# A hybrid decoder step: the head loop's sigmoids as exp(-ln(1+exp(-x))) on ScalarE, and the SiLU product one channel group later

## The diff under test

ScalarE now does the whole sigmoid: three passes in place (exp(-x), ln(1+.), exp(-.)) instead of one, each waiting for the one before, for the three SiLUs of a head (24 in all) and for the five gate blocks (40 in all). VectorE drops its add and reciprocal in both places and keeps the product. In the convolution, VectorE multiplies group g by its sigmoid after it has convolved group g + 1. ScalarE no longer waits for `s_rows_done` before a gate block, and its last pass writes `gates` directly.

```diff
--- before.py
+++ after.py
@@ -762,7 +762,7 @@
             act.activation(scal[:, 4, 0:NP, :], tmp[:, 200:232].rearrange("p (n h) -> p n h", n=NP), ACT.Exp).then_inc(s_g_ready, 1)
             act.activation(scal[0:TS, 4, NP, :], tmp[0:TS, 232:240], ACT.Exp).then_inc(s_g_ready, 1)
 
-            KCH = 3 + NT + 2
+            KCH = 3 + NT + 2 + 2 * 3 + 2 * NT
             with act.Fori(0, H) as h:
                 ch.loop(h, KCH)
                 act.wait_ge(s_cst_ps, 1 + h + 1)
@@ -783,16 +783,19 @@
                                            ACT.Copy, scale=HD ** -0.5).then_inc(s_raw_done, 1)
                     if g < 3:
                         act.wait_ge(s_conv_done, h * 3 + (g + 1))
-                        act.activation(ex[:, g, :], co[:, g, :], ACT.Exp, scale=-1.0).then_inc(s_exp_co, 1)
+                        step(act.activation(ex[:, g, :], co[:, g, :], ACT.Exp, scale=-1.0))
+                        step(act.activation(ex[:, g, :], ex[:, g, :], ACT.Ln, bias=1.0))
+                        act.activation(ex[:, g, :], ex[:, g, :], ACT.Exp, scale=-1.0).then_inc(s_exp_co, 1)
                 act.wait_ge(s_co_done, h * 3 + 2)
                 act.activation(ex[:, 0:2, :], co[:, 0:2, :], ACT.Square).then_inc(s_sq_done, 1)
 
                 def gate_exp(n):
                     R = rows_of[n]
                     act.wait_ge(s_rows_ps, 1 + h * NT + (n + 1))
-                    if n >= 2:
-                        act.wait_ge(s_rows_done, 1 + h * NT + (n - 1))
-                    act.activation(sig[0:R, n % 2, :, :], PB[5 + n % 2][0:R, 0:3 * P].rearrange("p (g k) -> p g k", g=3), ACT.Exp, scale=-1.0).then_inc(s_rows_exp, 1)
+                    sg = sig[0:R, n % 2, :, :]
+                    step(act.activation(sg, PB[5 + n % 2][0:R, 0:3 * P].rearrange("p (g k) -> p g k", g=3), ACT.Exp, scale=-1.0))
+                    step(act.activation(sg, sg, ACT.Ln, bias=1.0))
+                    act.activation(gates[0:R, n, :, :], sg, ACT.Exp, scale=-1.0).then_inc(s_rows_exp, 1)
 
                 gate_exp(0)
                 act.wait_ge(s_D_ps, h + 1)
@@ -1495,7 +1498,7 @@
             step(tt(scal[:, 2, :, :], scal[:, 0, :, :], scal[:, 3, :, :], ALU.mult))
             dve.wait_ge(s_bias_in, 48)
             dve.wait_ge(s_slots_moved, 16)
-            KD = 91
+            KD = 91 - 2 * 3 - 2 * NT
             with dve.Fori(0, H) as h:
                 ch.loop(h, KD)
 
@@ -1511,6 +1514,10 @@
                     ch.inc(cp(rawS[:, g, :, 0:3], cst[:, g, 0:24].rearrange("p (b s) -> p b s", b=B)))
                 dve.wait_ge(s_dve_own, ch.value())
                 cs_ = lambda g: co[:, g, TP:T].rearrange("p (b l) -> p b l", b=B)
+                def silu_mul(g):
+                    dve.wait_ge(s_exp_co, h * 3 + (g + 1))
+                    tt(co[:, g, :], co[:, g, :], ex[:, g, :], ALU.mult).then_inc(s_co_done, 1)
+
                 for g in range(3):
 
                     dve.wait_ge(s_raw_done, h * 7 + (4 if g == 0 else 4 + g))
@@ -1527,18 +1534,14 @@
                             ch.inc(cp(ct[:, k, 0:3], rawP[:, k, TP:TP + 3]))
                         step(cp(ct[:, :, 3:27].rearrange("p g (b l) -> p g b l", b=B), rawS[:, :, :, L:L + 3]))
                         dve.sem_inc(s_ct_ready, 1)
-                    dve.wait_ge(s_exp_co, h * 3 + (g + 1))
-                    step(ts(ex[:, g, :], ex[:, g, :], 1.0, None, ALU.add))
-                    step(dve.reciprocal(ex[:, g, :], ex[:, g, :]))
-                    tt(co[:, g, :], co[:, g, :], ex[:, g, :], ALU.mult).then_inc(s_co_done, 1)
+                    if g:
+                        silu_mul(g - 1)
+                silu_mul(2)
 
                 def gate_mul(n):
                     R = rows_of[n]
                     dve.wait_ge(s_rows_exp, h * NT + (n + 1))
                     b = PB[5 + n % 2]
-                    s = sig[0:R, n % 2, :, :]
-                    step(ts(s, s, 1.0, None, ALU.add))
-                    step(dve.reciprocal(gates[0:R, n, :, :], s))
                     tt(gates[0:R, n, 0, :], gates[0:R, n, 0, :], b[0:R, 0:P], ALU.mult).then_inc(s_rows_done, 1)
 
                 gate_mul(0)
```

## The program it belongs to

```python
proj = h @ w_in          # q/k/v/z/beta/alpha, attention q/k/v, gate_a, gate_b
out = full[:, 0:L] * w[0]
for i in range(1, DN_CONV):                 # DN_CONV = 4
    out = out + full[:, i:i + L] * w[i]
qkv = jax.nn.silu(out)                      # q, k, v of 8 heads of 128
q, k = l2norm(q) * DN_DK ** -0.5, l2norm(k)
o, s = gated_delta(q, k, v, beta, g, s0)    # chunked WY form
o = rmsnorm(o, norm_w) * jax.nn.silu(z)
mixed = jax.nn.sigmoid(gate_a) * o_a + jax.nn.sigmoid(gate_b) * o_b
x = x + mixed @ w_out
x = x + hier_moe(rmsnorm(x, norm_ffn_w), ...)   # 64 experts, top 2
```

## The kernel as it stood

| | |
|---|---|
| time, median of 3 runs | 1897.67 us (1886.64 to 1900.22) |
| the profiled execution's span | 1881.6 us |
| setup, 0 to 90 us | TensorE busy 90.00 us |
| head loop, 90 to 1050 us | TensorE busy 894.99, VectorE 585.12, ScalarE 219.52, GpSimd 118.55 us; granted clock 0.95 |
| mixer's tail, 1050 to 1145 us | TensorE busy 84.93 us |
| experts, 1145 us to the end | TensorE busy 482.49 us, DMA engines 0.91 busy |
| VectorE's reciprocals in the head loop | L1541 x40, 102.0 us (2551 ns each); L1532 x24, 85.3 us (3555 ns each) |

### Profiler output for the unedited kernel

How to read it: one execution, slowest core, us unless ns; L and a number is a source line. 1 busy time by engine, 2 the same in 40 slices (tenths; PEclk the granted TensorE clock), 3 DMA queues, 4 the chain that set the end, 5 groups by cost and what they waited for, 6 DMA issues and landing times.

```text
span 1881.6 us, 20925 instructions
## 1 busy us (share of the span) xinstructions
PE 1518.6 (81%) x6916; PEld 871.1 (46%) x6916; DVE 811.0 (43%) x1700; ACT 331.7 (18%) x887; POOL 199.7 (11%) x301
## 2 busy tenths in 40 slices
PE   6699998999989999899999798276777767777681
PEld 5356657567575675755757553232222222222220
DVE  1156475564755647656466323522121221212124
ACT  3012223122221222212222211010011100101002
POOL 1201111011110111001110100210000000000002
PEclk9899999899998999989999699588888888888886
DMA  7921011120110301103012230469999999999994
GB/s 155 247 58 35 24 46 35 46 56 24 46 33 24 79 24 46 33 24 80 24 23 100 74 118 23 137 245 375 381 372 383 373 378 378 373 382 372 381 356 176
DMA packets 245054, 307.66 MB, mean 164 GB/s; under 512 B 19708, under 2 KB 223446, under 8 KB 236438
## 3 DMA queue, kind: packets, MB, share of 16 engines
q1 hardware_dynamic: 231622, 263.06, 43.3%
q0 software_dynamic: 8800, 27.52, 4.1%
q10 hardware_dynamic: 4608, 16.78, 2.2%
HBM read 273.50 MB, written 34.83 MB: 164 GB/s over the span
## 4 chain that ended last, share of the span: by engine, by line
PE 57%; SPq 24%; DVE 6%; DMA 5%; issue 4%; ACT 3%; POOL 0%; ACTq 0%; DVEq 0%; POOLq 0%
PE PB L1049 13%; SPq L521 13%; PE PB L1066 11%; SPq L520 6%; PE PB L1072 5%; SPq L524 4%; DMA arena<-in_w_up 4%; PE PB L1327 4%; PE PB L1055 4%; PE PB L1383 3%; PE PB L1183 1%; PE PB L1155 1%; PE PB L1403 1%; DVE arena L1541 1%; PE PB L1012 1%
## 5 line engine op out<-in xcount | busy, mean ns | idle before, releaser
L1383 PE MATMUL PB<-arena 128*64 128x512 f32 x1024 | 284.9, 708 | 164.0 <-DMA arena<-in_w_up 160.1
L1049 PE MATMUL PB<-arena 128*128 128x512 f32 x512 | 252.0, 655 | 0.0
L1383 PEld LDWEIGHTS PB<-arena 128*64 128x64 f32 x1024 | 80.1, 162 | 343.0 <-DMA arena<-in_w_up 179.0
L1066 PE MATMUL PB<-arena 128*128 128x384 f32 (+1 forms) x640 | 213.6, 487 | 0.0
L1867 DVE TENSOR_SCALAR arena<-arena 128x256 f32<-128x256 f32 x32 | 9.4, 294 | 447.6 <-ACT arena L928 447.6
L1049 PEld LDWEIGHTS PB<-arena 128*128 128x128 f32 x512 | 107.2, 213 | 132.5 <-issue 132.1
L1072 PE MATMUL PB<-arena 128*128 128x128 f32 x1280 | 160.4, 281 | 2.4 <-ACT arena L815 2.4
L877 ACT ACTIVATE arena<-PB 128x512 f32<-128x512 f32 (+3 forms) x116 | 60.0, 521 | 547.0 <-PE PB L1391 319.3
L1072 PEld LDWEIGHTS PB<-arena 128*128 128x128 f32 x1280 | 152.5, 195 | 7.3 <-ACT arena L815 3.2
L1066 PEld LDWEIGHTS PB<-arena 128*128 128x128 f32 (+1 forms) x640 | 109.0, 174 | 88.2 <-issue 29.0
L1403 PE MATMUL PB<-arena 128*64 128x512 f32 x512 | 116.9, 598 | 1.1 <-ACT arena L877 1.1
(11 more groups left out here) (396 smaller groups left out, 1790.3 us busy)
## 6 DMA issues: line engine op xcount, KB each, us to landing
arena<-in_w_gate SPq DMA_DIRECT2D x64, 1024.0 KB, 13.6
arena<-in_w_up SPq DMA_DIRECT2D x64, 1024.0 KB, 14.4
arena<-in_w_down SPq DMA_DIRECT2D x64, 1024.0 KB, 13.3
arena<-in_w_in SPq DMA_DIRECT2D x56, 512.0 KB, 5.5
ye_d<-arena ACTq DMA_DIRECT2D x32, 512.0 KB, 8.2
ye_d<-mixed SPq DMA_DIRECT2D x2, 2048.0 KB, 15.7
Sb<-in_state_dn SPq DMA_DIRECT2D x8, 512.0 KB, 4.0
out<-Sb POOLq DMA_DIRECT2D x8, 512.0 KB, 3.9
```

Of the source, the lines that this page charges most:

```text
L1049: last = mm(PB[g][:, :], wch[:, c, g, :], hT[:, c, 0:TP], start=c == 0, stop=c == KC - 1)
L1066: last = mm(PB[5 + n % 2][0:R, 0:3 * P], hT[:, c, n * P:n * P + R], wrow[:, c, :, :].rearrange("p g k -> p (g k)"), start=c == 0, stop=c = ...
L1383: last = mm(gu_bank[a][half[k], :], xT[:, a, c, half[k]], wgu[a][:, k, c, :], start=c == 0, stop=c == KC - 1)
```

## On the chip

Change in run time: +0.76%.

The changed kernel took 1903.08 us (median; 1899.73 to 1906.97), the kernel before 1887.35 us (1882.70 to 1900.22) in the same session: a ratio of 1.0076, 95% interval 1.0052 to 1.0100, some 16 us. The profiled executions span 1905.1 and 1881.6 us, with a mean granted clock (the share of its full speed that TensorE was allowed) of 0.875 and 0.889.

A forecast was written before the change was run, and what follows sets the result against it. TensorE was taken to set the head loop's pace (busy 895 of 960 us), with the experts DMA bound and unchanged. Per head +1.0 + 1.0 - 2.08, about -0.1 us, -1 us over 8 heads, gave 1897 us, between 1885 and 1908.

The forecast's parts named there:

- Three dependent passes: Gate blocks on ScalarE: about 1.4 us instead of one 0.46 us pass, so the instruction behind starts about 1.0 us later.
- TensorE's waits ahead of the norm matmuls and of the sample chain: Waits at L1092 (0.7 us) and L1194 (1.5 us), behind gate blocks 1 and 4: each grows by 1.0 us per head.
- the third of 2.08: Wait at L1202: VectorE ready 1.9 us earlier, TensorE arrives 1.0 later, so 2.08 us per head vanishes, no more gained.
- The SiLU reciprocals: Convolution: the 24 reciprocals, 85 us of VectorE, win nothing when moved, because VectorE has slack there.
- the clock's term: TensorE's clock over the heads: no change counted in the sum; a gain would make the end faster.
- a gain from an emptier VectorE: Way to a faster end: TensorE's clock or GpSimd gains; no row showed a sign; faster by over 1% had 0.12.
- The forecast's way to slower: Gate blocks: three passes cost 1.5 us more than one, two waits grow by 3.0 against 2.08, 7 us over heads, 1905.

## Afterwards

### Why the prediction was wrong: the waits came as forecast, and the clock, taken as fixed, fell

**The time.** Forecast was 1897 us, no change that can be told; measured were 1903.08 against 1887.35 us, 0.76% slower beyond the interval. The forecast was 1 us taken off 1897.67, the median of three runs of the kernel before; set against the median of eight, the same step gives 1886. That 1897 comes nearer to the measured time is luck.

**The main cause is TensorE's granted clock.** TensorE runs at either of two speeds, full or half. In seven heads of the profiled executions the time at half clock rose from 84.7 to 137.4 us, by 52.7. These heads became 23.5 us longer, of which 1 us is idle time of TensorE; the rest is the same matmuls run slower (805.9 us busy instead of 783.4). In all eight executions of the changed kernel the mean granted clock of the whole run was 0.875 to 0.879; in 35 executions of the kernel before it was 0.883 to 0.891. The same sum holds for every kernel tried: length less waits less that of the kernel before, over the added half-clock time, gives 0.41 to 0.48 us lost per us at half clock. (Changed kernel: 861.0 - 31.1 = 829.9, before 837.5 - 30.0 = 807.5, 22.4 us for 52.7. The kernel with its waits filled is counted with the unfilled ones.) An estimate from the medians of all executions agrees: by clock and time the changed kernel spent 464 us at half clock in the whole run and the kernel before 426, and 15 us for these 38 is 0.40.

**Why the clock fell is shown for one place and open for the other.** Behind the wait ahead of the small chain for the sample tokens, which grew from 1.5 to 2.6 us, 24 matmuls took up to 5.14 us instead of 2.84 in five of eight heads, and 10.1 us were lost in seven. Given useless matmuls in its two grown waits, and with no dependence shortened, the changed kernel fell from 1903.1 to 1892.1 us, and these 24 matmuls took 2.84 us in all eight heads. At the head's start, where no wait changed, the four projections lost another 12.9 us, and filling the waits gave none of that back (293.3 us against 291.6, before 278.7).

The Trainium skill, "TensorE: Matmul & The Clock Gate", section "What's actually happening", says that the array's clock passes either all or half of its pulses, by how busy the engine has lately been. The trace agrees on the two levels: 1.00 in a 2 us wait, 0.50 behind it, 5.14 instead of 2.84 us. By the profile's busy time, though, TensorE was fully busy where the clock fell at the head's start, in the middle of 64 matmuls of 128x32.

**Three dependent passes start the instruction behind them on ScalarE 1.0 us later: right.** It was 1.11 us.

**TensorE's waits ahead of the norm matmuls and of the sample chain grow by 1.0 us each, the third of 2.08, inside that chain, vanishes, in sum -0.1 us a head: right to about 0.1 us in each term.** They grew by 1.1 and 1.1, the third went from 2.08 to 0, and the sum came to +0.15 us a head instead of -0.1.

**The SiLU reciprocals win nothing: right.** With them alone moved to ScalarE the kernel took 1885.5 against 1886.7 us.

**The step that failed is that the waits sum to the time, with the clock's term put at nothing.** The prediction put 2.08 us won on the same scale as 2 x 1.0 us lost, and looked for the clock only as a gain from an emptier VectorE, of which it saw no sign. The sign was on the page before: a granted clock of 0.95 in the head loop means some 96 us at half clock already (an estimate, 2 x 0.05 x 960), and that share can grow. It grew by 52.7 us in seven heads, which cost 22.4 us where the waits cost 1. The matmuls between two moved waits need not run at the speed they had. With only the last of the five gate blocks on ScalarE, TensorE waits 3.3 us a head instead of 4.3, and the kernel took 1901.7 against 1886.4 us. With only the second gate block there the waits grew by 1.1 us a head, 9 us in the run, and the kernel took 22 us more.

**The forecast's way to slower was another.** It had dearer passes, 1905 us. The time came near, and the cause wasn't that: passes of 0.46, 0.52 and 0.52 us follow each other 0.03 to 0.04 us apart.

**What stays open.** Why the clock falls behind a wait in one head and not in the next isn't settled. Behind the same wait of 2.6 us it fell in five heads of eight in the changed kernel and in all eight with only the last gate block moved, where five heads in a row have the same slow places and start 122.9 us apart. Nor is it settled why the head's start took longer in every profiled kernel with a moved gate block. It did even where two gate blocks were put behind the instructions that TensorE waits for, so that no wait was longer than before (291.4 us in seven heads against 278.7). The place in time of the whole head seems to matter beside the waits, but no run shifted a head in time and left all else alone. It is also open how far 16 us is a property of the change: another small shift may land better or worse.

### What to carry to other kernels

Where TensorE is busy above 90% and still waits in several places, a sum of waits is not yet a time: look for full and half granted clock behind each wait and in the stretches without one, and give the range the cost of some more stretches at half clock. When a long operation is moved to an engine that is nearly idle, put it behind the instructions that others wait for: with the second and the fifth gate block each put behind the ScalarE instruction that follows it, the same move was 0.3% faster than before (1881.0 against 1886.7 us), where as written it was 0.8% slower. Time taken from an engine that nobody waits for is worth nothing, here 85 us of reciprocals.

### What the runs showed of the hardware

TensorE's clock halved behind a wait of 2.6 us, in a loop where no wait of it is longer and it is busy 93% of the time. It also halved with no wait at all: in every head of all eight kernels, while TensorE worked through 64 matmuls of 128x32 without a pause, 3 to 6 us behind the first of them (in one head 1.00 for 5.8 us of them, then 0.50). The Trainium skill, "TensorE: Matmul & The Clock Gate", section "A second HAM failure mode: psum-queue depth-cycling", describes a kernel whose short idle pauses between groups of matmuls let the clock swing between its two levels. The swing is seen here too, with 85 us at half clock in seven heads of the kernel before, though one swing of each head begins with no pause ahead of it, and the number of stretches changed from head to head of one execution although the instructions and waits were the same.

At half clock not all work takes twice as long. 24 matmuls of 128x128 went from 2.84 to 5.14 us, a factor of 1.8, which is 0.45 us lost per us. 16 of 128x512 at the head's start went from 7.13 to 9.87 us with their first 5.5 us at half clock, 0.50 us lost per us, so these did take twice as long. Over whole heads it was 0.41 to 0.48.

Filling two waits of each head with 14 matmuls of constants gave time back (1903.1 to 1892.1 us).
